# The rows of two late experts combined on chip by matrix products, the other pairs gathered earlier

## What was changed

Experts 14 and 15 are no longer stored and gathered. The rows of expert 14 stay in yrow and those of expert 15 go to a buffer of their own; for each expert and group of 32 rows a table `share` holds at [slot, token] the token's weight for that expert. The matrix engine multiplies the tables with the rows (`late`): 12 products per token tile and expert, each with 32 rows of the array, 128 tokens and 256 columns, the four column quarters in four row groups and four banks. To build the tables, the positions and weights are transposed, stored to memory, and read back broadcast to all partitions. The six pair gathers, now with the late experts' slots marked out of bounds and their target buffers set to zero first, are issued when the store of expert 13 has landed. The vector engine combines the pairs ahead of the branch for large experts, and adds the products behind it in two operations per token tile. In layer 0 the last eight units of modulation products now wait for the second token tile, and their evacuations stand behind the squares.

```diff
@@ -212,7 +215,10 @@
         junk = place("junk", 768, f32, [3, 256], over=o_s + 18432)
         ga = place("ga", 1024, over=o_s + 12288)
         gb = place("gb", 1024, over=o_s + 16384)
-        pairs = [(ga, gb), (xg, yrow), (place("ga2", 1024, over=o_th), place("gb2", 1024, over=o_th + 4096))]
+        pairs = [(xg1[:], h[:, 1, :]), (h[:, 2, :], xg[:]), (ga[:], gb[:])]
+        yrow15 = place("yrow15", 768, f32, [3, 256], over=o_th + 9216)
+        share = place("share", LATE * GROUPS * TOK, f32, [LATE, GROUPS, TOK], over=o_tl)
+        wrow = place("wrow", 4 * TOK, f32, [4, TOK], over=o_s + 12288)
         oh = place("oh", 288, f32, [3, CAP], over=o_s + 12288)
         iota = place("iota", 128, over=o_s + 16384)
         xTo = place("xTo", 1024, f32, [8, 128], over=o_s + 12288)
...
@@ -320,6 +331,7 @@
         sg3 = sg[:, 0:384].rearrange("p (s n) -> p s n", s=GROUPS)
         hid3 = hid[:, 0:384].rearrange("p (s n) -> p s n", s=GROUPS)
         yrow3 = yrow[:, 0:768].rearrange("p (s n) -> p s n", s=GROUPS)
+        late_ps = [ps[:, 0:4, 0:256], ps[:, 4:8, 256:512], ps[:, 0:4, 256:512]]
         xg3 = [t[:, 0:768].rearrange("p (s n) -> p s n", s=GROUPS) for t in (xg, xg1)]
 
         def expert_src(l, e, u):
...
@@ -627,25 +647,23 @@
                 pool.wait_ge(s_xtp, l + 1)
                 gather(1)
                 gather(2)
-                for e in range(1, NE):
+                for e in range(1, NE - LATE + 1):
                     if e + 2 < NE:
                         pool.wait_ge(s_xT, NE * l + e + 1)
                         gather(e + 2)
-                    if e == NE - 2 and l == 0:
+                    if e == NE - 4 and l == 0:
                         finish(2)
                     scatter(e - 1)
-                scatter(NE - 1)
-                pool.wait_ge(s_ysc, 768 * (l + 1))
-                overflow_pool(pool, l)
-
+                pool.wait_ge(s_ysc, 48 * (NE - LATE) * (l + 1))
+                pool.wait_ge(s_wcol, 2 * l + 2)
                 for t in range(TB):
                     for k, dst in enumerate(pairs[t]):
                         pool.indirect_dma_start(
-                            out=dst[:], out_offset=None, in_=ysl,
-                            in_offset=bass.IndirectOffsetOnAxis(ap=di[:, 3 * k + t:3 * k + t + 1], axis=0),
+                            out=dst, out_offset=None, in_=ysl,
+                            in_offset=bass.IndirectOffsetOnAxis(ap=die[:, 3 * k + t:3 * k + t + 1], axis=0),
                             bounds_check=SLOTS - 1, oob_is_err=False).then_inc(s_ga[t], 16)
-
-                pool.wait_ge(s_dn, 2 * NE * (l + 1))
+                overflow_pool(pool, l)
+
                 if l == 0:
                     pool.wait_ge(s_mdone, 32)
                     load_par(2)
...
@@ -1054,9 +1072,31 @@
                                         for o in range(2):
                                             last = mm(ps[0:CAP, 5 + o, :], hTo[:, kk, 0:CAP], w[:, k, 512 * o:512 * o + 512], kk == 0, kk == 3)
                                 last.then_inc(O["u"], 1)
+                    pe.wait_ge(O["y"], 6 * NE)
+
+                def late(t, e):
+
+
+                    rows = (yrow3, yrow15)[e]
+                    for s in range(GROUPS):
+                        for j in range(4):
+                            g = slice(32 * j, 32 * j + 32)
+                            last = mm(late_ps[t][:, j, :], share[g, e, s, 128 * t:128 * t + 128], rows[g, s, :],
+                                      e + s == 0, e + s == LATE + GROUPS - 2)
+                    return last
+
+                late(0, 0)
+                pe.wait_ge(s_yev, NE * (l + 1))
+                late(0, 1).then_inc(s_oc, 1)
+                late(1, 0)
+                late(1, 1).then_inc(s_oc, 1)
+                pe.wait_ge(s_gu, 3 * l + 1)
+                late(2, 0)
+                late(2, 1).then_inc(s_oc, 1)
                 if l == 0:
+                    pe.wait_ge(s_gu, 2)
                     for q in range(40, 48):
-                        plain(q, q // 44)
+                        plain(q, 4 + q // 44)
 
         def overflow_act(act, l):
             O = OV[l]
...
@@ -1278,9 +1318,9 @@
                         chunk_out(j)
                 else:
                     router_in(1)
-                    rows(7, 0)
-                    rows(8, 1)
                     squares(0)
+                    rows(7, 4)
+                    rows(8, 5)
                     for j in range(SPL):
                         split(WF + j)
                     for q in range(4):
@@ -1310,9 +1350,9 @@
 
                 def y_rows(e, i=None):
                     act.wait_ge(s_dn, count(2 * (NE * l + e + 1), i, 2))
-                    if e or l:
-                        act.wait_ge(s_ysc, count(48 * (NE * l + e), i, 48))
-                    nc.scalar.activation(yrow3, ps[:, 5:8, 0:256], ACT.Copy).then_inc(s_yev, 1)
+                    if (e or l) and e + 1 < NE:
+                        act.wait_ge(s_ysc, count(48 * ((NE - LATE) * l + e), i, 48))
+                    nc.scalar.activation(yrow15[:] if e + 1 == NE else yrow3, ps[:, 5:8, 0:256], ACT.Copy).then_inc(s_yev, 1)
 
                 def expert(e, i=None):
                     silu_gate(e, i)
@@ -1326,7 +1366,12 @@
                         ps[:, b, :].rearrange("p (k n) -> p k n", k=4)[:, :, 0:CAP].rearrange("p k (s n) -> p k s n", s=GROUPS), ACT.Copy)
                 last.then_inc(s_xT, 1)
                 expert(0)
+                act.wait_ge(s_wcol, 2 * l + 1)
+                for a in range(4):
+                    act.dma_start(wcd[l, :, 32 * a:32 * a + 32], wcol[32 * a:32 * a + 12, 1, :]).then_inc(s_wrow, 16)
                 expert(1)
+                act.wait_ge(s_wrow, 80 * l + 64)
+                act.dma_start(wrow[:], wcd[l].rearrange("(q t) p -> q (t p)", q=4).partition_broadcast(128)).then_inc(s_wrow, 16)
                 with act.Fori(0, 6) as i:
                     nc.scalar.activation(small[:, 159:160], cst[:, C_ONE:C_ONE + 1], ACT.Silu).then_inc(s_ach, 1)
                     expert(2, i)
@@ -1412,6 +1457,9 @@
             link(V.tensor_tensor(pos[:, 1, :], pos[:, 1, :], cnt[:, 0, :], ALU.add))
             link(V.tensor_tensor(pos[:, 2, :], pos[:, 2, :], c01, ALU.add))
             link(V.scalar_tensor_tensor(out=rank, in0=pos[:, :, 0:1], scalar=1.0, in1=sel[:, :, 0:1], op0=ALU.add, op1=ALU.mult))
+            col = wcol[:, 0, 0:12].rearrange("p (q t) -> p t q", q=4)
+            link(V.scalar_tensor_tensor(out=col[:, :, 0:2], in0=pos[:, :, NE - LATE:NE], scalar=1.0, in1=sel[:, :, NE - LATE:NE],
+                                        op0=ALU.add, op1=ALU.mult))
             dve.wait_ge(s_iota, 16 * (l + 1))
             V.tensor_tensor(oh[:], iota[:, 0:CAP].unsqueeze(1).to_broadcast([128, 3, CAP]), rank.to_broadcast([128, 3, CAP]),
                             ALU.is_equal).then_inc(s_oh, 1)
@@ -1445,6 +1493,23 @@
             link(V.tensor_reduce(out=mx, in_=tot, axis=AX.X, op=ALU.max))
             V.tensor_copy(mxi[:, 0:1], mx).then_inc(s_mx, 1)
             dve.wait_ge(s_mx, l + 1)
+
+            place_in, over, early = rt[:, 0:6], rt[:, 6:12], rt[:, 12:18]
+            for k, one in enumerate((oh1, oh2)):
+                link(V.tensor_tensor(t16, one, off.unsqueeze(1).to_broadcast([128, 3, 16]), ALU.mult))
+                link(V.tensor_reduce(out=place_in[:, 3 * k:3 * k + 3], in_=t16, axis=AX.X, op=ALU.add))
+            link(V.tensor_tensor(place_in, df, place_in, ALU.subtract))
+            link(V.tensor_scalar(over, place_in, float(CAP), BIG, ALU.is_lt, ALU.mult))
+            V.tensor_tensor(dio[:, 0:6], over, df, ALU.add)
+            link(V.tensor_scalar(early, place_in, float(CAP), BIG, ALU.is_ge, ALU.mult))
+            link(V.tensor_tensor(early, early, df, ALU.add))
+            link(V.tensor_scalar(over, df, off[:, NE - LATE:NE - LATE + 1], BIG, ALU.is_ge, ALU.mult))
+            V.tensor_tensor(die[:, 0:6], early, over, ALU.add)
+            share1, share2 = rt[:, 18:24].rearrange("p (t e) -> p t e", t=3), rt[:, 24:30].rearrange("p (t e) -> p t e", t=3)
+            link(V.tensor_tensor(share1, oh1[:, :, NE - LATE:NE], w1.unsqueeze(2).to_broadcast([128, 3, LATE]), ALU.mult))
+            link(V.tensor_tensor(share2, oh2[:, :, NE - LATE:NE], w2.unsqueeze(2).to_broadcast([128, 3, LATE]), ALU.mult))
+            link(V.tensor_tensor(col[:, :, 2:4], share1, share2, ALU.add))
+            V.transpose(wcol[:, 1, :], wcol[:, 0, :]).then_inc(s_wcol, 1)
 
 
         @block.vector
...
@@ -1733,11 +1799,33 @@
 
                 expert(0)
                 expert(1)
+
+                dve.wait_ge(s_wrow, 80 * (l + 1))
+                for e in range(LATE):
+                    for s in range(GROUPS):
+                        nc.vector.scalar_tensor_tensor(out=share[:, e, s, :], in0=wrow[:, e, :], scalar=cst[:, C_EU + s:C_EU + s + 1],
```

(96 more changed lines are left out.)

## The computation

```python
def hier_moe(h, w_rg, b_rg, w_re, b_re, w_gate, w_up, w_down):
    x = h.reshape(-1, D)                                  # N = 384 tokens, D = 1024
    g_prob = softmax(x @ w_rg + b_rg); g_p, g_idx = top_k(g_prob, 1)
    e_logits = (x @ w_re + b_re).reshape(N, 4, 4)
    e_sel = take_along_axis(e_logits, g_idx[:, :, None], axis=1)[:, 0]
    e_p, e_idx = top_k(softmax(e_sel), 2)
    weights = g_p * e_p / sum(e_p, axis=-1, keepdims=True)
    expert_id = g_idx * 4 + e_idx
    combine = sum(one_hot(expert_id, 16) * weights[..., None], axis=1)
    hid = silu(einsum('nd,edf->nef', x, w_gate)) * einsum('nd,edf->nef', x, w_up)
    hid = hid * combine[:, :, None]
    return einsum('nef,efd->nd', hid, w_down)

for l in range(2):                                        # DEPTH
    y = y + g1 * mixer_l(modulate(rms_norm(y, norm1_g[l]), sh1, sc1))   # l=0: conv | attention, l=1: Fourier
    y = y + g2 * hier_moe(modulate(rms_norm(y, norm2_g[l]), sh2, sc2), ...)
return rms_norm(y, final_norm_g)                          # and the new keys and values
```

## Where the time went without the edit

| what | before |
|---|---|
| median of 3 runs | 1036.8 us (1031.81 to 1037.89) |
| profiled execution, own time | 1033.77 us |
| its span | 1032.0 us |
| mean granted clock of the matrix engine | 0.906 of full |
| matrix engine (PE) busy | 860.4 us, 83% |
| vector engine (DVE) busy | 372.1 us, 36% |
| chain that ended last, PE / DMA / DVE | 76% / 7% / 6% |
| tokens of layer 0 done (trace) | 605.99 us |
| tokens of layer 1 done (trace) | 1019.63 us |

### One profiled run, no edit

How to read it: one execution, slowest core, us unless ns; L and a number is a source line. 1 busy time by engine, 2 the same in 40 slices (tenths; PEclk the granted TensorE clock), 3 DMA queues, 4 the chain that set the end, 5 groups by cost and what they waited for, 6 DMA issues and landing times.

```text
span 1032.0 us, 26525 instructions
## 1 busy us (share of the span) xinstructions
PE 860.4 (83%) x11818; PEld 646.7 (63%) x11818; DVE 372.1 (36%) x578; ACT 194.3 (19%) x389; POOL 339.6 (33%) x361
## 2 busy tenths in 40 slices
PE   4699977757959999999999319996899999999930
PEld 2599944447955777777776205695667777777720
DVE  1578969642271211211210082135322112122006
ACT  1544156341111100100100031122001001001001
POOL 3248724210024244343343422001423433433242
PEclk9899989976958999999999659998699999999975
DMA  9983549992187999999999895015599999999823
GB/s 361 309 275 111 216 166 380 398 387 90 39 331 272 394 413 417 415 417 414 413 412 390 293 356 204 1 41 237 207 382 406 412 416 415 415 414 413 339 81 142
DMA packets 82261, 314.65 MB, mean 305 GB/s; under 512 B 16144, under 2 KB 34980, under 8 KB 57488
## 3 DMA queue, kind: packets, MB, share of 16 engines
q1 hardware_dynamic: 59840, 272.12, 67.0%
q0 software_dynamic: 17184, 39.39, 10.5%
q10 hardware_dynamic: 5168, 2.16, 0.8%
HBM read 304.56 MB, written 21.13 MB: 316 GB/s over the span
## 4 chain that ended last, share of the span: by engine, by line
PE 76%; DMA 7%; DVE 6%; ACT 4%; issue 3%; POOL 2%; ACTq 1%; POOLq 0%; SPq 0%; DVEq 0%
PE ps L668 75%; DMA raw<-in_w_in_even 1%; DMA ysl<-yrow,stab 1%; DMA raw<-in_w_mod 1%; DMA gb<-ysl,di 1%; DMA par<-modd 1%; DVE y L1763 1%; DMA modd<-mset 1%; POOL small L477 1%; ACTq L1139 1%; DMA mgain<-in_norm_g 1%; PE ps L726 1%; DVE gb L1760 1%; DVE gb L1762 0%; DVE tmp L1533 0%
## 5 line engine op out<-in xcount | busy, mean ns | idle before, releaser
L668 PE MATMUL ps<-wring,xT 128*32 128x256 f32 x6144 | 343.0, 383 | 4.4 <-issue 2.5
L668 PEld LDWEIGHTS ps<-wring,xT 128*32 128x32 f32 x6144 | 239.6, 111 | 101.4 <-issue 8.8
L620 POOL DMA_INDIRECT ysl<-yrow,stab x96 | 95.7, 996 | 289.4 <-ACT yrow L1315 252.9
L668 PE MATMUL ps<-wring,hT 128*32 128x256 f32 x3072 | 172.5, 379 | 1.9 <-issue 1.9
L668 PEld LDWEIGHTS ps<-wring,hT 128*32 128x32 f32 x3072 | 120.7, 110 | 47.4 <-issue 2.8
L1722 DVE TENSOR_TENSOR hid<-ps,sg 128x384 f32<-128x384 f32 x32 | 17.9, 558 | 324.0 <-ACT sg L1309 324.0
L612 POOL DMA_INDIRECT xg<-xs,stab x90 | 91.8, 1020 | 36.5 <-issue 26.8
L668 PE MATMUL ps<-H,hTh 128*128 128x256 f32 x336 | 99.5, 296 | 0.0
L668 PE MATMUL ps<-H,hTl 128*128 128x256 f32 x336 | 97.5, 290 | 0.0
L668 PE MATMUL ps<-L,hTh 128*128 128x256 f32 x336 | 97.2, 289 | 0.0
L668 PE MATMUL ps<-raw,cS 128*32 128x256 f32 x768 | 56.4, 438 | 28.7 <-DMA raw<-in_w_mod 25.2
(11 more groups left out here) (239 smaller groups left out, 845.6 us busy)
## 6 DMA issues: line engine op xcount, KB each, us to landing
wring<-in_w_gate_exp SPq DMA_DIRECT2D x64, 1024.0 KB, 12.8
wring<-in_w_up_exp SPq DMA_DIRECT2D x64, 1024.0 KB
wring<-in_w_down_exp SPq DMA_DIRECT2D x64, 1024.0 KB, 18.3
raw<-in_w_mod SPq DMA_DIRECT2D x48, 1024.0 KB, 10.3
raw<-in_w_in_even SPq DMA_DIRECT2D x10, 1024.0 KB, 20.0
par<-modd POOLq DMA_DIRECT2D x10, 1024.0 KB, 12.0
raw<-in_w_out_even SPq DMA_DIRECT2D x4, 1024.0 KB, 13.0
raw<-in_w_fnet SPq DMA_DIRECT2D x4, 1024.0 KB, 23.3
```

What stands on the lines that cost most here:

```text
L620: pool.indirect_dma_start(out=ysl4, out_offset=bass.IndirectOffsetOnAxis(ap=stab[:, 16 * s + e:16 * s + e + 1], axis=0), in_=yrow3[:, s, : ...
L668: return nc.tensor.matmul(out, a, b, start=start, stop=stop)
```

## Measured

Change in run time: -1.0%.

| | before | after |
|---|---|---|
| median (lowest to highest), 4 runs each | 1036.07 us (1031.81 to 1037.89) | 1026.12 us (1021.96 to 1027.11) |
| ratio, 95% interval | | 0.990 (0.9874 to 0.9925) |
| span of the profiled execution | 1032.0 us | 1024.1 us |
| PE busy | 860.4 us | 885.5 us |
| DVE busy | 372.1 us | 411.8 us |

The change gains 10 us, 1.0% (0.75 to 1.26%). The two profiled executions differ by 7.9 us. Cut at the same events, their traces say where. A stage runs from the event above it to its own; "evacuation 13" is the start of the copy of expert 13's rows out of the banks, "tokens done" the small memset behind the last addition to y.

What follows compares the result with a forecast made beforehand. A chain of transfers and vector work was taken to set each layer's end while the matrix engine idles. Gains of 14 and 8 us less 3 give 19 us, so about 1018 us, range 1008 to 1030.

Steps and rivals of the forecast that it cites:

- The likeliest outcome: Whole kernel: faster by over 1%, chance 0.80, against 0.13 for within 1% and 0.07 for slower.
- Early gathers: Gathers behind expert 13's store: first pair at 567 and near 988 us, layers ending 14 and 8 us earlier.
- Combining, test, additions: Layer ends: combining ends near 580 and 1001, test 2.5 us, vector operations 7.5 us; all ends near 592 and 1011.
- The term for the test: Branch test for large experts, behind the combinations at each layer's end: 2.5 us.
- the wait for the third tile: End of each layer: besides the vector operations, a wait for the third tile's products, which the combinations don't hide.
- Row groups: Late products: if four row groups overlap, a tile's two experts take 2.7 us, hidden behind the combinations except the third.
- The strongest rival: Late products: 72 run one by one at 0.44 us, layer 0 gains almost nothing, total about 1044 us; slower: 0.07.
- Share tables: Expert stages: broadcast transfer, six operations, memset and transpose may stall expert 3; 1 us per layer.
- The term that failed: postponed products and the loads behind them, "another 1 us": Postponed modulation products and the loads behind them may give another 1 us back.

## Looking back

### Why the prediction was right, and which term was not

The main cause of the measured 10 us: in each layer the gathers of the token pairs start two experts earlier, 11 us behind the evacuation of expert 13 instead of 38 and 30, and run during experts 14 and 15, so that the tokens are done 13.1 us sooner after that evacuation in layer 0 and 9.6 us sooner in layer 1. Of these 22.7 us the kernel gives 8.5 back in the Fourier stage, because eight units of modulation products were moved behind the tokens and the loads that need their buffers moved with them. Another 3.3 us go in the expert stages, to the share tables, and 3.1 us in stretches that no run explains. That the early gathers are the cause is read from the traces; no run has them without the other parts of the change.

The forecast was 22 us gained and 3 us given back, 1018 us; the traces show 22.7 gained and 14.9 given back, and the median was 1026.12 us. The gain was foreseen well and the losses were not. The time lies within 1008 to 1030 because that range was wide. The likeliest outcome, faster by over 1%, is not decided: 0.96% by the medians, 0.75 to 1.26% by the interval.

- **Early gathers.** Forecast: first pair used 21 us behind the evacuation of expert 13 in layer 0 and 19 us in layer 1, tokens done 14 and 8 us earlier. Measured: 22.1 and 16.7 us, and 13.1 and 9.6 us for the two stages. In time counted from the start, layer 0's tokens were done 10.3 us earlier and layer 1's 7.9. In layer 0 the step from evacuation to first pair did not get shorter (21.0 us before, counted from expert 15); it only began earlier. In layer 1, with the weight stream ending, it was 15.0 us before.
- **Combining, test, additions.** Forecast for layer 1: combinations end near 1001, 2.5 us for the test of the largest expert, end near 1011. Counted from the evacuation of expert 13 that is 32 and 42 us; measured were 30.6 and 41.2, with 0.9 us for the step with the test (1.55 in layer 0). That the times from the start agree even better (1001.2 and 1011.8) is luck: the forecast left out that layer 1 would start earlier by what layer 0 gained, and this gain was given back on the way. The term for the test was too large, and the wait for the third tile (2.0 and 2.3 us) made up for it; the forecast has about 2 us for that wait in layer 0 and none in layer 1.
- **Row groups.** The strongest rival was that the new products with 32 rows would run one by one. They don't: their records come every 57 ns for 256 columns, and the 24 products of a token tile took 2.87 us at full clock, where one by one, at the forecast's 0.44 us each, they would take 10.6. A product over the full array takes 5.32 us for 16 records of 384 columns in the Fourier stage, 333 ns each, so 222 ns for 256 columns; the four row groups give 3.9 times that. The Trainium skill, page "TensorE: Matmul & The Clock Gate", section "Why this matters for your kernels", says that products sliced to distinct groups of 32 rows run at once and gives 3.07 times for four of 512 columns; the trace agrees on the overlap and shows more for a long series.
- **Share tables.** Forecast 1 us a layer. The matrix engine waited 2.0 us in layer 0 and 1.3 in layer 1 for the transpose behind the tables. Built at the end of the experts instead, they cost no wait there, and both expert stages were within 0.4 us of the kernel before, with the broadcast of the shares unchanged. So it was the vector engine's order, not the bandwidth. The median was then 1020.55 us, but with a ratio of 0.983 to 0.992 that does not stand clear of the kernel after; the traces carry this reading.
- **The term that failed: postponed products and the loads behind them, "another 1 us".** Measured 8.5 us in the Fourier stage. What I missed is that the products also free the buffers: the load queue waited 34.7 us at a stretch for the matrix engine, and from about 585 us the transfer engines were nearly empty, with two modulation and four Fourier units of 1 MB still to come. These landed too late: the last modulation unit at 605.5, after which the Fourier products could start at 607.95 (their input was ready at 605.6), the third Fourier unit at 615.1. The copies between the first two groups of Fourier products were due at 614.5, but stand behind the splitting of that unit in the order of their engines, so the matrix engine idled 5.65 us instead of 1.17. Its next twelve records then took 7.29 us, at a granted clock of 0.55, instead of 4.56. So the 8.5 us are 2.3 ahead of the first group, 3.5 between the groups and 2.7 from the clock. With four of the eight units run ahead of the late products, the stage fell to 53.7 us (54.5 before) and the median to 1017.7 us (ratio 0.9828 against 0.990 for the changed kernel). With the tables moved too it was 1015.4 us. That 1018 us was met without this loss is in part chance, since the other losses were still larger than the 2 us left in the forecast for them.
- **What the loss is worth alone.** The kernel before with only the postponement took 1.0039 times as long (1.0022 to 1.0057), 4 us, not the 9 that I expected: the Fourier stage grew by 8.1 us, but the tokens of layer 0 were done 5.8 us sooner, since stores and gathers no longer shared the transfer engines with the loads (gathers: median 5.4 to 6.3 us to landing instead of 8.0 to 8.3). The Trainium skill, page "DMA: Bandwidth & Descriptors", section "Queues, rings and completion order", says that each transfer engine takes turns between the queues that have work, a packet at a time; these landings are in line with that. In the changed kernel the gathers meet the modulation loads instead (median 10.0 to 13.6 us to landing), so this payback is not in its sum. With four of the units run early the loads went on through the combining as well, and the tokens still took only 46.4 us.
- **Open.** Projection and router of layer 1 took 2.2 us longer than before (1.5 in the projection, at a mean granted clock of 0.93 instead of 0.96); in the four experiments the same two stages took between 1.2 us less and 2.2 us more than before. The 0.9 us ahead of the experts of layer 0 were 2.0 where only the postponement was changed, which comes later in the program, so they look like scatter between executions. I tested neither.

### What to carry to other kernels

When work is postponed because nobody waits for its result, look at what it frees: buffers of a ring pass the delay on to every load behind it, and these may be wanted soon. Read the load queue's own waits, and the stretches in which the transfer engines are empty, beside the chain. Work that is set into a loop's idle gaps should go where its inputs have long landed; tables needed only at the end of 16 experts had no business waiting for a transfer at the third.

### What the runs showed of the hardware

- Matrix products with 32 rows in four row groups, each into its own bank, ran at 57 ns per record of 256 columns, as dense as products in four column groups (55 ns).
- The same instructions at two clocks: 48 records took 2.87 us at 579.62, at a granted clock of 1.00 (2.4 GHz), and 4.55 us at 1004.61, where the engine had idled 3.2 us and the mean granted clock was 0.64, part of them at the lower level of 1.2 GHz. A gap of this length does not always do it: behind 3.7 us of idling at 573.81 the clock was 0.63, and behind 3.5 us at 995.92 it was 1.00; what decides is not shown.
- Where the program loads a register from on-chip memory and branches on it, the matrix engine idled 3.5 to 3.7 us ahead of the late products, and the vector engine 0.9 to 1.6 us.
- The six indirect gathers of a layer's token pairs landed in 5.4 to 6.3 us (medians) with nothing loading beside them, and in 8.0 to 8.3 or 10.0 to 13.6 us beside loads, with the transfer engines full in both (328 to 463 GB/s in the kernel before, 366 to 453 in the kernel after). What makes the difference between the last two is not shown.
